# Low halves of 16 weight tiles made by a negated copy and an accumulating DMA instead of a VectorE difference

**Profile.** The page is one execution under the profiler, slowest core; times in us unless marked ns, Lnnn a source line. Parts: engine busy times, 40 slices in busy tenths (PEclk is TensorE's granted clock), DMA queues, the critical chain, the costliest instruction groups (busy, mean ns, idle before and its releaser), DMA issues.

```text
span 841.0 us, 18038 instructions
## 1 busy us (share of the span) xinstructions
PE 828.7 (99%) x6848; PEld 825.1 (98%) x6848; DVE 716.0 (85%) x1078; ACT 431.8 (51%) x782; POOL 145.2 (17%) x114
## 2 busy tenths in 40 slices
PE   8999999999999999999999999999999999999995
PEld 7999999999999999999999999999999999999995
DVE  4899898989999967666569899989999998977775
ACT  7753636454333234764326566646655656533453
POOL 2283837566000000000002300000000003400000
PEclk9999999999999999999999999999999999999998
DMA  9423233442342342326932123333333333334543
GB/s 262 126 77 115 87 86 88 138 121 84 97 120 76 100 112 76 102 75 92 201 107 77 50 75 102 101 101 115 108 104 100 102 100 112 101 105 106 133 83 114
DMA packets 190334, 89.00 MB, mean 106 GB/s; under 512 B 36344, under 2 KB 188812, under 8 KB 190244
## 3 DMA queue, kind: packets, MB, share of 16 engines
q1 hardware_dynamic: 186097, 86.29, 38.4%
q10 hardware_dynamic: 4171, 1.82, 0.8%
HBM read 83.79 MB, written 3.51 MB: 104 GB/s over the span
## 4 chain that ended last, share of the span: by engine, by line
PE 95%; DVE 2%; ACT 1%; issue 1%; SPq 1%; DMA 0%; ACTq 0%; DVEq 0%
PE psum L2109 36%; PE psum L2115 18%; PE psum L2279 17%; PE psum L2284 9%; PE psum L2412 6%; PE psum L2307 4%; PE psum L2418 3%; PE psum L2312 2%; PE psum L2152 1%; PE psum L2159 0%; PE psum L2150 0%; PE psum L2087 0%; SPq L601 0%; DVE y L2044 0%; SPq L602 0%
## 5 line engine op out<-in xcount | busy, mean ns | idle before, releaser
L2109 PE MATMUL psum<-act,w_hi 128*128 128x260 f32 x1984 | 258.6, 283 | 0.0
L2109 PEld LDWEIGHTS psum<-act,w_hi 128*128 128x128 f32 x1984 | 246.3, 188 | 0.0
L2115 PE MATMUL psum<-act,w_lo 128*128 128x260 f32 x992 | 139.9, 283 | 0.0
L1295 DVE TENSOR_TENSOR w_lo<-raw,w_hi 128x1024 fp32r<-128x1024 f32 x78 | 102.0, 1309 | 34.9 <-ACT w_hi L699 34.4
L2115 PEld LDWEIGHTS psum<-act,w_lo 128*128 128x128 f32 x992 | 128.0, 188 | 0.0
L639 POOL TENSOR_TENSOR gate_a<-gate_a,prods 128x512 f32<-128x512 f32 x72 | 109.5, 1521 | 81.0 <-ACT prods L784 72.6
L2279 PE MATMUL psum<-act,w_hi 128*128 128x260 f32 x704 | 111.4, 282 | 0.7 <-ACT tmp L1051 0.7
L2279 PEld LDWEIGHTS psum<-act,w_hi 128*128 128x128 f32 x704 | 96.8, 188 | 0.9 <-ACT tmp L1051 0.9
L1594 DVE TENSOR_TENSOR w_lo<-raw,w_hi 128x1024 fp32r<-128x1024 f32 (+1 forms) x68 | 81.7, 1204 | 15.3 <-ACT w_hi L972 15.3
L699 ACT ACTIVATE w_hi<-raw 128x1024 fp32r<-128x1024 f32 x78 | 81.9, 1052 | 21.1 <-PE psum L2115 16.7
L972 ACT ACTIVATE w_hi<-raw 128x1024 fp32r<-128x1024 f32 (+1 forms) x68 | 69.6, 1030 | 41.0 <-PE psum L2284 25.8
(11 more groups left out here) (264 smaller groups left out, 1248.1 us busy)
## 6 DMA issues: line engine op xcount, KB each, us to landing
raw<-in_w_in SPq DMA_DIRECT2D x56, 512.0 KB, 3.8
raw<-in_w_up SPq DMA_DIRECT2D x44, 512.0 KB, 3.8
raw<-in_w_down SPq DMA_DIRECT2D x16, 448.0 KB, 3.8
v<-in_x_prompt SPq DMA_DIRECT2D x8, 512.0 KB, 7.4
raw<-in_w_b_out SPq DMA_DIRECT2D x8, 512.0 KB, 4.0
raw<-in_w_a_out SPq DMA_DIRECT2D x8, 512.0 KB, 5.8
raw<-in_w_o SPq DMA_DIRECT2D x8, 512.0 KB, 4.3
raw<-in_w_down SPq DMA_DIRECT2D x8, 512.0 KB, 4.0
```

Source lines behind the costliest of these rows:

```text
L1295: ve.tensor_tensor(w_lo[:, slot, 0:k, :], raw[:, s, 0:k, :], w_hi[:, slot, 0:k, :], ALU.subtract).then_inc(lo_done, 1)
L2109: pe.matmul(a[:, h, :], w_hi[:, s, j, :], rhs(k, part)[:, h * H:(h + 1) * H], start=start and part == 0, stop=False)
L2115: last = pe.matmul(a[:, h, :], w_lo[:, s, j, :], rhs(k, 0)[:, h * H:(h + 1) * H], start=False, stop=stop)
```

**Starting point.**

- Time, median of 3: 843.18 us (843.01 to 843.22)
- Profiled execution, own time: 842.84 us
- Its span: 841.0 us
- Busy: TensorE / weight loads / VectorE / ScalarE / GpSimd: 828.7 / 825.1 / 716.0 / 431.8 / 145.2 us
- Mean granted TensorE clock: 0.996
- Chain that ended last: 95% TensorE

**Reference program.**

```python
h = _rmsnorm(x, g_mix)
z = h @ w_in      # -> a_val, a_gate, b_B, b_C, b_x, g_A, g_B, each 1024 wide
u = a_val * sigmoid(a_gate); v = causal_dwconv31(u) + bias
v = _layernorm(v, ln_a_g, ln_a_b)
y_a = silu(v) @ w_a_out
y_b = (b_B * causal_dwconv3(b_C * b_x)) @ w_b_out
x = x + (sigmoid(g_A) * y_a + sigmoid(g_B) * y_b) @ w_o
# then RMSNorm, w_up (1024 x 5632), conv3, silu gate, w_down, final RMSNorm
```

**Change tried.** For 16 tiles VectorE's difference is left out. ScalarE, after it has made the high half, writes its negative into the low half's slot; GpSimd waits for that, issues a DMA that adds the raw tile onto it, waits until the DMA has landed and only then counts the low half as done. VectorE waits for all 16 before it begins to evict the next stage.

```diff
+        w_neg, w_left = sem("w_neg"), sem("w_left")
@@ gpsimd, between the convolution sums and the token sums
+            for step in range(2 * KT):
+                pool.wait_ge(w_neg, step + 1)
+                pool.wait_ge(lo_done, G_GATE + RING + step)
+                pool.dma_start(w_lo[:, step % RING, :, :], raw[:, step % RING, :, :], accum_op=ALU.add).then_inc(w_left, 16)
+                pool.wait_ge(w_left, 16 * (step + 1))
+                pool.sem_inc(lo_done, 1)
+
@@ scalar, gate_step
                 hi_split(g + RING, s)
+                sc.wait_ge(hi_done, g + RING + 1)
+                sc.activation(w_lo[:, s, :, :], w_hi[:, s, :, :], ACT.Copy, scale=-1.0).then_inc(w_neg, 1)
@@ vector, gate_step
-                lo_split(g + RING, s)
@@ vector, before the loop that evicts the w_a_out units
             ve.wait_ge(yb_gated, START + KT)
+            ve.wait_ge(lo_done, G_AOUT + RING)
```

**Outcome.** Run time went up by 2.7%.

The kernel takes 864.62 us (863.75 to 869.05) against 843.10: 21.5 us more, a ratio of 1.0266 (1.0246 to 1.0286).

A forecast was written before the change was run, and what follows sets the result against it. TensorE was taken to bound the kernel. Pile-up of 8 us plus 6.0 for the last round made 14 us against 7.7 allowed, a stall of about 6 us: 843.2 + 6 = 849 us, range 842.8 to 870.

The forecast's parts named there:

- TensorE bounds the stage, and lighter work on VectorE wins nothing: TensorE busy all 42 us of the stretch, VectorE 27.56; taking about 1.3 us per tile off VectorE wins nothing.
- ScalarE has room for the extra pass: Each tile adds a ScalarE pass over 1024 columns, about 1.05 us, which its 63% load leaves room for.
- Serial rounds pile up and hold VectorE's first eviction of the next stage: DMAs issued singly pile up over 16 rounds, 8 us; VectorE waits for all 16 before evicting the next stage's first unit.
- The allowance: At the stage's end, the last low half must land by about 398.2, 7.7 us after its negative, or TensorE stalls.
- A round of 5.5 to 6.5 us, taken as 6.0: Estimated time of one GpSimd DMA round, from 3.8 us for plain traffic plus a second read stream and GpSimd's issue.
- The time between tiles, 5.49 us: Interval at which ScalarE's splits come; a DMA round above it piles up, by 0.5 us each over 16 rounds.
- the prediction's own sum: At the stage's end, 8 us pile-up plus 6.0 last round, 14 us against 7.7 allowed: TensorE stalls about 6 us.
- The clock: TensorE was taken at full granted clock in the 42 us stretch; no term for a lower clock was included.
- The x_again burst: The last two DMAs run inside these transfers, during which a plain 512 KB load lands in 8.6 us, not 3.8.
- The way to no change: DMA lands in under 5.5 us, the last in under 7.7; slack absorbs it, time stays 843.3 us; chance 0.38.

**Why the prediction was right in direction and wrong in size.**

The main cause, measured: GpSimd waited for each accumulating DMA to land before it issued the next. With the same 16 DMAs and at most two in flight, the kernel took 844.45 us in place of 864.62, against 843.07 before. The measured 864.6 us lies inside the wide range that I gave, 842.8 to 870, but the rise is 21.5 us where I had forecast 6.

**TensorE bounds the stage, and lighter work on VectorE wins nothing: right.** TensorE was busy for all 42 us of the stretch from 345 to 387 us before; VectorE's load there fell from 27.56 to 19.28 us, and no variant came out faster than the kernel before.

**ScalarE has room for the extra pass: right.** It rose from 26.62 to 34.82 us in those 42 us. With a plain copy in place of the add, the pass still there, the kernel took 843.43 us.

**Serial rounds pile up and hold VectorE's first eviction of the next stage: right.** VectorE stood 27.6 us before that eviction, until GpSimd counted the last tile. The allowance was nearly right: I had said that the last tile must land by about 398.2 us. With two in flight it landed at 398.5 and TensorE waited 1.0 us; with a plain copy in place of the add it landed at 397.4 and TensorE did not wait. So the limit was nearer 397.4: I had left out the 0.6 us from the landing to the start of VectorE's eviction.

**A round of 5.5 to 6.5 us, taken as 6.0: wrong, this is the step that failed.** From first to last issue the 16 rounds took (410.18 - 302.83) / 15 = 7.16 us each. In the middle it was 7.0 us on average ((379.33 - 323.39) / 8), at the end, beside the x_again transfers, 8.0 to 8.3. My estimate came from a plain load's 3.8 us. The trace of the change has 6.2 us from issue to landing (GpSimd's 0.87 us of issuing lies inside it), then about 0.7 us until the next issue, for the count and the next waits. A copy by the same path landed in 4.6 us; the add is worth 1.6 us of landing.

**The time between tiles, 5.49 us: wrong, the other way.** It was read from ScalarE's splits at 378.90 and 384.39 us, where ScalarE ran faster than TensorE because it was behind: one of its steps, where the mean and variance sums are made, had taken 8.2 us (306.20 to 314.38). TensorE's unit takes 5.76 us (its units start at 387.11 and 392.87 in the kernel before), and over the whole stage the high halves came 5.87 us apart before ((388.36 - 300.36) / 15) and the negatives 5.96 us apart in the change ((390.80 - 301.45) / 15), which had begun to delay its own weight loads. So the pile-up was 15 x (7.16 - 5.96) = 18 us where I had 8: the step's mistake took back a part of the round's, which was the larger. In the prediction's own sum, 18 + 6.9 for the last landing - 7.7 allowed = 17 us of stall, where I had 6; TensorE's idle time was 17.5 us. That fit is a little better than the sum deserves, as the allowance was 0.8 us too long and the last negative came 1.4 us later than I had it.

**The clock: left out of the sum.** In the long idle time the granted clock went to 0.50, and the next 28 matmuls took 5.43 us instead of 3.50. It had already been down once before, behind two short waits for low halves of 2.2 and 1.8 us, where 20 matmuls took 4.43 us instead of 3.00. Of the 22.0 us by which the span grew, 17.5 are idle time of TensorE and 3.4 these slower matmuls; about 1 us is not placed.

**The x_again burst: seen, but its share not priced.** Cutting those four transfers to one eighth brought 859.44 us, so it is worth 5.2 us and the rounds without it 16.5. The serial rounds also stretched the collision: SyncE issues each x_again transfer only behind a weight load that waits for a freed raw slot, so they went out at 385.5, 393.8, 401.6 and 410.4 us, one beside each of the last four rounds.

**The way to no change: named, and its condition was about right.** I had written that an accumulating DMA landing in under 5.5 us, and the last one in under 7.7, would leave the time at 843.3; a copy in its place, 4.6 us to land and 5.9 for the last, gave 843.43. The condition leaves out the 0.7 us between a landing and the next issue. I gave this way 0.38; it failed on the same term as the forecast, the length of a round.

**What to carry to other kernels.**

Before a transfer takes over work that repeats every step, compare the whole round of one issue (time to issue, to land, to be counted) with the step, and multiply the excess by the number of steps: 1.2 us over 15 steps put the last low half 18 us further behind here. If the issuer waits for each landing, latency sets that round; issuing the next before waiting for the last (two semaphores, one for each parity) removed 20.2 of 21.5 us without touching the transfers. Read the step from the engine that bounds the stage, and not from one that is catching up.

**What the runs showed of the hardware.**

- A 512 KB accumulating DMA from SBUF to SBUF, issued by GpSimd, landed in 6.2 us (4.6 to 7.6) and took GpSimd 0.87 us to issue; the copy of the same shape 4.6 us (2.9 to 5.9) and 0.53 us. With up to two of the former in flight the median was 6.3 us.
- In this case large packets on SyncE's queue slowed GpSimd's transfers more than small ones did. Beside x_again transfers in 128-byte packets the accumulating DMA landed in 7.3 us; beside the same bytes in 16 KB packets it took 9.3 us, while x_again itself fell from 10.4 to 7.6, and the kernel went from 864.62 to 871.27 us. This fits the Trainium skill, DMA: Bandwidth & Descriptors, section "Queues, rings and completion order", by which a DMA engine takes turns between its queues and drains a whole packet of one before it goes to the next. A packet is there a group of typically 9 to 17 descriptors, and not the single run of 128 bytes or 16 KB that the profile counts; if the turns of x_again grew longer with its runs, the accumulating DMA would wait longer for its own. That this is the mechanism was not isolated here.
- The granted TensorE clock was at 1.00 until 400 us, 0.71 from 400 to 405 us, behind two waits of TensorE of 2.2 and 1.8 us, 0.84 from 405 to 410 us, and 0.50 from 410 to 420 us; TensorE had stood idle for 13.3 us up to 418.49. From there it was busy all through, and the clock was 0.75 from 420 to 425 us and 1.00 from 425 to 430.
